# Encoder layer on 8 cores: projections of the recurrence a turn ahead, halvings on transposed affinities, two more weight slots at the start of the experts

### What is the reference?

```python
def gla_chunkwise(q, k, v, log_f):            # per head and direction, chunks of 64 tokens
    bcum = jnp.cumsum(log_f, axis=3)
    q_in = q * jnp.exp(bcum)
    k_in = k * jnp.exp(-bcum)
    k_out = k * jnp.exp(b_last - bcum)
    att = jnp.where(mask, jnp.einsum('bhnck,bhnsk->bhncs', q_in, k_in), 0.0)
    o_intra = jnp.einsum('bhncs,bhnsv->bhncv', att, v)
    delta = jnp.einsum('bhnck,bhncv->nbhkv', k_out, v)
...
    _, S_prev = lax.scan(step, S0, (decay, delta))        # S = d * S + delta
    o_inter = jnp.einsum('bhnck,nbhkv->bhncv', q_in, S_prev)

def expert_choice_moe(h, w_router, w_gate, w_up, w_down):
    cap = EC_FACTOR * L // N_EXPERTS                      # 256
    aff = jax.nn.softmax(jnp.einsum('bld,de->ble', h, w_router), axis=-1)
    gates, idx = lax.top_k(jnp.swapaxes(aff, 1, 2), cap)
    xs = jax.vmap(lambda hb, ib: hb[ib])(h, idx)
    a = jax.nn.silu(jnp.einsum('becd,edf->becf', xs, w_gate)) * jnp.einsum('becd,edf->becf', xs, w_up)
    y = jnp.einsum('becf,efd->becd', a, w_down) * gates[..., None]
    return scatter-add of y to the tokens idx
```

### What does the change do?

1. Recurrence: every even turn has two gate pieces and one query piece (before: two gate pieces, and in half of the even turns two query pieces). TensorE makes the two gate pieces in the odd turn ahead, one inside (between the scores and the state products) and one behind the state products; the query piece it makes inside the even turn. ScalarE takes them where it did. VectorE adds the output of block k-1 straight behind the states of block k, not at the end of its turn.
2. Router: the affinities are transposed once, so that a partition holds one (token block, expert) and the columns 128 tokens. The mask is one instruction that also sums its row; a product with one column and a 0/1 matrix adds up the eight partitions of each expert in both halves. `mid` and `low` are kept by steps with one column each. The final mask is transposed back. The iota table is loaded at the start of this stage and not behind it.
3. Experts: steps 5 and 6 have slots of their own in space that is used for other things later, and seven steps are loaded in the router's stage.
4. Semaphores of the four LayerNorms are shared; their order is the same.

```diff
@@ -666,9 +668,11 @@
             if k % 2 == 0 and 0 <= k + 4 < NB:
                 for n in (k + 4, k + 5):
                     out.append(("f", hb(n)[0], hb(n)[1], hb(n)[3]))
-                if (k + 4) % 8 == 0 or (k + 2) % 8 == 0:
-                    h, b = ((k + 4) // 8, 0) if (k + 4) % 8 == 0 else ((k + 2) // 8, 2)
-                    out += [("q", h, 0, b), ("q", h, 0, b + 1)]
+                h, b = divmod(k + 6, 8)
+                if k == -4:
+                    out.append(("q", 0, 0, 0))
+                if h < 4:
+                    out.append(("q", h, 0, b // 2))
             if k >= NB - 2:
                 n = 5 * (k - NB + 2)
                 out += [("g", i // 4, 0, i % 4) for i in range(n, 16 if k == NB else n + 5)]
...
@@ -683,6 +687,20 @@
             if p[0:3] not in SLICES:
                 SLICES.append(p[0:3])
         SLAST = [max(n for n, (_, p) in enumerate(PIECES) if p[0:3] == s) for s in SLICES]
+        def turn_emits(k):
+            n0 = PFIRST.get(k, 0)
+            here = list(range(n0, n0 + len(turn_pieces(k))))
+            if k == -4 or k >= NB - 2:
+                return here[:1], here[1:]
+            if k % 2 == 0:
+                return here[2:], []
+            n1 = PFIRST.get(k + 1, 0)
+            ahead = list(range(n1, n1 + len(turn_pieces(k + 1)))) if k + 1 < NB - 2 else []
+            return ahead[:1], ahead[1:2]
         PIDX = {p: n for n, (_, p) in enumerate(PIECES)}
         PBANK = (0, 1, 4)
...
@@ -832,12 +850,12 @@
                 if 0 <= k + 1 < NB:
                     turn_k_pe(pe, k + 1)
                     scores_hg_pe(pe, k + 1)
-                mine = range(PFIRST.get(k, 0), PFIRST.get(k, 0) + len(turn_pieces(k)))
-                for n in mine[:1]:
+                inner, outer = turn_emits(k)
+                for n in inner:
                     piece_pe(pe, n)
                 if 0 <= k + 1 < NB:
                     pairs_pe(pe, k + 1)
-                for n in mine[1:]:
+                for n in outer:
                     piece_pe(pe, n)
             for n in range(16):
...
@@ -1012,14 +1030,14 @@
                         dve.tensor_copy(vh[3][:, tc, :], ps4((2, 3, 5, 6)[tc % 4])[:, 3, :]).then_inc(s_vv, 1)
                 if 0 <= k < NB:
                     states_dve(dve, k)
+                if k >= 1:
+                    out_hg_dve(dve, k - 1)
                 if 0 <= k + 2 < NB:
                     in_dve(dve, k + 2)
                 if 0 <= k + 1 < NB:
                     mask_dve(dve, k + 1)
                 if 0 <= k + 3 < NB:
                     scan_dve(dve, k + 3)
-                if k >= 1:
-                    out_hg_dve(dve, k - 1)
             for n in range(16):
                 dst = tbs(catT[:, n // 4, :], n % 4)
                 dve.wait_ge(s_na, 2 * n + 2)
...
@@ -1401,18 +1419,20 @@
         loTM, hiTM, mgTM = smallp[:, 0:256], smallp[:, 256:512], smallp[:, 512:768]
         acc = acc_t[:, :].rearrange("p (a c) -> p a c", c=1024)
         rhs4 = Fb(4224, 1024).rearrange("p (a f) -> p a f", f=4)
         aff, pos = Fb(2048, 256), Fb(2304, 256)
         mx, rs = Fb(2560, 16), Fb(2576, 16)
-        low, low2, mid, hit = Fb(2592, 16), Fb(2608, 16), Fb(2624, 16), Fb(2640, 16)
-        cnt = Fb(2656, 16)
         mask, tri = rmask_t[:, 0:256], rmask_t[:, 256:384]
+        affT, maskT, grp = Fb(3072, 256), Fb(3328, 256), Fb(3584, 128)
+        low, mid, hit, won, cnt = Fb(3712, 1), Fb(3713, 1), Fb(3714, 1), Fb(3715, 1), Fb(3716, 1)
         s_tri, s_acc = sem("tri_loaded"), sem("h2_back")
         s_rex, s_rv, s_bis, s_cnt = sem("router_exp"), sem("router_vector"), sem("bisect_vector"), sem("bisect_counts")
         s_pos, s_rix = sem("choice_positions"), sem("choice_columns")
+        s_aft, s_afc, s_grp = sem("choice_transposed"), sem("affinities_stored"), sem("group_matrix_loaded")
         def te(t):
             return t.rearrange("p (a e) -> p a e", e=16)
...
@@ -1424,6 +1444,8 @@
             return c[:, :, None].broadcast_to([128, 16, 16])
         def rt_sp(sp):
+            sp.dma_start(out=grp, in_=c_grp).then_inc(s_grp, 16)
+            sp.dma_start(out=Fb(0, 2048), in_=c_iota).then_inc(s_iota, 16)
             for i in range(2):
                 sp.wait_ge(s_h2s[i], 128)
...
@@ -1436,11 +1458,20 @@
                 pool.wait_ge(s_h2s[i], 128)
         def rt_pe(pe):
+            pe.wait_ge(s_rv, 5)
+            for h in range(2):
+                ins = pe.transpose(ps[3][:, 128 * h:128 * h + 128], aff[:, 128 * h:128 * h + 128], ident)
+            ins.then_inc(s_aft, 1)
+            pe.wait_ge(s_grp, 16)
             for it in range(NITER):
-                pe.wait_ge(s_bis, 5 * it + 2)
-                pe.matmul(ps[it % 2][:, 0:256], onesR, mask, start=True, stop=True).then_inc(s_cnt, 1)
+                pe.wait_ge(s_bis, 5 * it + 3)
+                pe.matmul(ps[it % 2][:, 0:1], grp, cnt, start=True, stop=True).then_inc(s_cnt, 1)
             pe.wait_ge(s_rv, 6)
+            for h in range(2):
+                ins = pe.transpose(ps[3][:, 128 * h:128 * h + 128], maskT[:, 128 * h:128 * h + 128], ident)
+            ins.then_inc(s_aft, 1)
+            pe.wait_ge(s_rv, 7)
             pe.wait_ge(s_tri, 16)
             pe.matmul(ps[2][:, 0:256], tri, mask, start=True, stop=False)
             for d in range(1, 16):
...
@@ -1465,30 +1496,32 @@
             dve.reciprocal(rs, rs).then_inc(s_rv, 1)
             dve.wait_ge(s_rv, 4)
             dve.tensor_tensor(te(aff), te(aff), per_token(rs), ALU.mult).then_inc(s_rv, 1)
-            lows = [low, low2]
-            dve.memset(lows[0], 0.0)
             dve.memset(mid, 0.5).then_inc(s_bis, 1)
-            dve.wait_ge(s_rv, 5)
+            dve.memset(low, 0.0).then_inc(s_bis, 1)
+            dve.wait_ge(s_aft, 1)
+            dve.tensor_copy(affT, ps[3][:, 0:256]).then_inc(s_afc, 1)
+            dve.wait_ge(s_afc, 1)
             for it in range(NITER):
                 half, n = 2.0 ** -(it + 1), 5 * it
-                lo, nxt = lows[it % 2], lows[(it + 1) % 2]
+                total = ps[it % 2][:, 0:1]
                 dve.wait_ge(s_bis, n + 1)
-                dve.tensor_tensor(te(mask), te(aff), per_expert(mid), ALU.is_ge).then_inc(s_bis, 1)
+                dve.tensor_scalar(maskT, affT, mid, 0.0, ALU.is_ge, ALU.add, accum_out=cnt).then_inc(s_bis, 1)
                 dve.wait_ge(s_cnt, it + 1)
-                dve.reduce_sum(cnt, ps[it % 2][:, 0:256].rearrange("p (a e) -> p e a", e=16), axis=AX.X).then_inc(s_bis, 1)
-                dve.wait_ge(s_bis, n + 3)
-                dve.scalar_tensor_tensor(hit, cnt, float(CAP), mid, ALU.is_ge, ALU.mult).then_inc(s_bis, 1)
+                dve.tensor_scalar(hit, total, float(CAP), half, ALU.is_ge, ALU.mult).then_inc(s_bis, 1)
+                dve.scalar_tensor_tensor(won, total, float(CAP), mid, ALU.is_ge, ALU.mult).then_inc(s_bis, 1)
                 dve.wait_ge(s_bis, n + 4)
-                dve.tensor_tensor(nxt, lo, hit, ALU.max).then_inc(s_bis, 1)
-                if it + 1 < NITER:
-                    dve.wait_ge(s_bis, n + 5)
-                    dve.tensor_scalar(mid, nxt, half / 2, None, ALU.add).then_inc(s_bis, 1)
-            dve.wait_ge(s_bis, 5 * NITER)
-            dve.tensor_tensor(te(mask), te(aff), per_expert(lows[NITER % 2]), ALU.is_ge).then_inc(s_rv, 1)
+                dve.scalar_tensor_tensor(mid, mid, -half / 2, hit, ALU.add, ALU.add).then_inc(s_bis, 1)
+                dve.wait_ge(s_bis, n + 5)
+                dve.tensor_tensor(low, low, won, ALU.max).then_inc(s_bis, 1)
+            dve.wait_ge(s_bis, 5 * NITER + 2)
+            dve.tensor_scalar(maskT, affT, low, None, ALU.is_ge).then_inc(s_rv, 1)
+            dve.wait_ge(s_aft, 2)
+            dve.tensor_copy(mask, ps[3][:, 0:256]).then_inc(s_rv, 1)
             r4 = [rhs4[:, :, f] for f in range(4)]
             maskf = mask.bitcast(F32)
-            dve.wait_ge(s_rv, 6)
+            dve.wait_ge(s_rv, 7)
             dve.tensor_tensor(mgTM, aff, maskf, ALU.mult).then_inc(s_rix, 1)
             dve.wait_ge(s_pos, 1)
             dve.tensor_tensor(pos, ps[2][:, 0:256], maskf, ALU.mult).then_inc(s_rix, 1)
...
@@ -1508,20 +1541,23 @@
         NS = 5
         xs3 = [RB[:, i * 2048:(i + 1) * 2048].rearrange("p (j c) -> p j c", c=256) for i in range(2)]
         cd3 = RB[:, 4096:6144].rearrange("p (a c) -> p a c", c=1024)
         sel = [RB[:, 6144 + i * 256:6400 + i * 256].rearrange("p (a t) -> p a t", t=128) for i in range(2)]
-        actT = [RB[:, 6656 + i * 256:6912 + i * 256] for i in range(2)]
-        ring = [Rb(i * 3072, 3072) for i in range(4)] + [RB[:, 7168:10240]]
-        wgu_b = [r[:, 0:2048].rearrange("p (h j c) -> p h j c", h=2, c=128) for r in ring]
-        wd_b = [r[:, 2048:3072] for r in ring]
+        actT = [RB[:, 14848 + i * 256:15104 + i * 256] for i in range(2)]
+        ring = [Rb(i * 3072, 3072) for i in range(4)] + [RB[:, 7168:10240], RB[:, 4096:7168]]
```

(87 more changed lines are left out.)

### Where does the old version spend its time?

One profiled execution on the slowest core, in us unless ns is written; L12 is line 12 of the kernel. 1 busy time (PEld: TensorE's weight loads), 2 busy tenths in 40 slices (PEclk: granted clock), 3 DMA queues, 4 the chain that ended last, 5 costly groups with the idle time before them and its releaser, 6 DMA issues.

```text
span 2781.9 us, 39621 instructions; the slowest of 8 cores (2764.4 to 2781.9 us)
## 1 busy us (share of the span) xinstructions
PE 2310.5 (83%) x12119; PEld 1846.7 (66%) x12119; DVE 1390.1 (50%) x2556; ACT 904.7 (33%) x1563; POOL 468.3 (17%) x764
## 2 busy tenths in 40 slices
PE   5789998878778879999348898988898999888883
PEld 4644444447767668778337787777787788777761
DVE  5446677635655354246431444444443444444458
ACT  5357777644554445433001111111111111111113
POOL 0000000002332200000002222222222222222214
PEclk9989999878777779999559999999999999999995
DMA  6110000020000223211619999999999999999963
GB/s 210 36 23 12 12 16 4 1 74 8 24 23 16 76 69 99 78 61 69 235 68 308 336 337 335 336 336 336 338 337 334 339 337 338 339 339 335 337 225 121
DMA packets 101586, 504.85 MB, mean 181 GB/s; under 512 B 13173, under 2 KB 14090, under 8 KB 66698
## 3 DMA queue, kind: packets, MB, share of 16 engines
q0 software_dynamic: 87840, 459.68, 51.7%
q1 hardware_dynamic: 13546, 42.64, 4.6%
HBM read 483.40 MB, written 16.78 MB: 180 GB/s over the span
## 4 chain that ended last, share of the span: by engine, by line
PE 56%; DMA 19%; DVE 12%; issue 6%; ACT 4%; POOL 1%; DVEq 1%; SPq 1%; PEld 0%; ACTq 0%; PEldq 0%; POOLq 0%
DMA SR<-w_gate_up 12%; PE psum L1591 10%; PE psum L373 8%; PE psum L1618 5%; PE psum L466 5%; DMA RB<-w_gate_up 5%; PE psum L1073 4%; PE psum L453 3%; PE psum L439 3%; DVE acc L1714 3%; PE psum L1604 3%; PE psum L1567 2%; PE psum L1578 1%; PE psum L222 1%; ACT SR L545 1%
## 5 line engine op out<-in xcount | busy, mean ns | idle before, releaser
L1591 PE MATMUL psum<-RB,SR 128*128 128x256 f32 x3280 | 453.0, 293 | 53.4 <-DMA SR<-w_gate_up 52.4
L1591 PEld LDWEIGHTS psum<-RB,SR 128*128 128x128 f32 x3280 | 428.1, 199 | 86.4 <-issue 80.3
L1700 DVE TENSOR_TENSOR RB<-sgt,psum 128x256 fp32r<-128x256 f32 x256 | 107.8, 421 | 648.9 <-ACT sgt L1653 620.2
L1653 ACT ACTIVATE sgt<-psum 128x256 f32<-128x256 f32 x256 | 98.8, 386 | 890.5 <-PE psum L1591 890.5
L1714 DVE TENSOR_TENSOR acc<-acc,psum 128x512 f32<-128x512 f32 x480 | 307.2, 681 | 1.3 <-PE psum L1618 1.1
L545 ACT ACTIVATE SR<-psum 128x1024 fp32r<-128x1024 f32 x256 | 259.6, 1027 | 115.1 <-PE psum L453 99.1
L1618 PE MATMUL psum<-RB 128*128 128x512 f32 x960 | 269.5, 403 | 11.4 <-DVE RB L1707 11.0
L373 PE MATMUL psum<-RA,SR 128*128 128x512 f32 x896 | 244.8, 429 | 13.9 <-DMA SR<-w_hg 8.5
L1545 POOL DMA_DIRECT2D SR<-w_down x205 | 109.1, 532 | 722.4 <-PE psum L1604 700.3
L1604 PE MATMUL psum<-SR,RB 128*128 128x512 f32 x820 | 221.0, 391 | 0.8 <-DVE RB L1700 0.8
L373 PEld LDWEIGHTS psum<-RA,SR 128*128 128x128 f32 x896 | 185.5, 211 | 54.2 <-issue 14.9
(11 more groups left out here) (275 smaller groups left out, 3426.5 us busy)
## 6 DMA issues: line engine op xcount, KB each, us to landing
SR<-w_gate_up POOLq DMA_DIRECT2D x205, 1024.0 KB
SR<-w_down POOLq DMA_DIRECT2D x205, 512.0 KB
RB<-w_gate_up POOLq DMA_DIRECT2D x51, 1024.0 KB
RB<-w_down POOLq DMA_DIRECT2D x51, 512.0 KB
x<-x SPq DMA_DIRECT2D x16, 512.0 KB, 4.8
SR<-w_hg POOLq DMA_DIRECT2D x16, 512.0 KB, 4.0
kvw<-w_kv POOLq DMA_DIRECT2D x16, 512.0 KB, 3.6
h<-wos SPq DMA_DIRECT2D x16, 512.0 KB, 2.6
```

The costliest lines, as they stand in the source:

```text
L1591: ins = pe.matmul(ps[4 + f % 2][:, h * 256:(h + 1) * 256], wgu_b[i][:, h, j, :], xs3[ex % 2][:, j, :], start=j == 0, stop=j == 7)
```

### How fast was the old version?

| | before |
|---|---|
| time, median of three runs | 2803.7 us (2797.68 to 2895.27) |
| the profiled execution: time, span of its slowest core | 2783.5 us, 2781.9 us |
| TensorE, VectorE, ScalarE, GpSimd busy over the span | 83%, 50%, 33%, 17% |
| DMA over the span | 504.85 MB, mean 181 GB/s |
| recurrence, eight turns from 786.6 to 861.5 us: TensorE, VectorE, ScalarE busy; granted clock | 59.7, 44.0, 39.2 us of 74.9; 0.73 |
| 1340 to 1426 us (router): TensorE, VectorE busy; granted clock; DMA | 21.1, 44.1 us of 86; 0.50; 172 GB/s |
| 1426 to 1464 us (lists, first gather, first product): granted clock; DMA | 0.52; 125 GB/s |
| 1490 to 2650 us (experts): TensorE busy; granted clock; DMA | 1027 us of 1160; 0.97; 337 GB/s |

### What did the forecast say?

The recurrence was taken as bound by a loop of waits over all engines, the experts by DMA. Savings of 50 + 22 - 3 + 5 + 9 = 83 us gave 2721 us, stated as 2725 us, range 2695 to 2760 us.

### What happened to the run time?

Faster: a run takes 4.4% less time than it did.

| | before | after |
|---|---|---|
| time, median | 2800.7 us | 2675.9 us |
| ratio, 95% interval | | 0.9555 (0.9532 to 0.9579) |
| profiled execution: time, span of its slowest core | 2783.5, 2781.9 us | 2675.4, 2673.8 us |

The kernel is 4.5% faster, 125 us of the median. It was run a second time beside the kernel before, on another occasion: 2666.8 us against 2784.9 us, ratio 0.9578 (0.9555 to 0.9601), 118 us. Medians here are of all runs and ratios of the fast runs alone, since in some executions one die is slow, whatever the kernel. The table places the difference. Its times are between the first or last starts of instructions in both kernels, in us, on core 1 and core 4.

A forecast was written before the change was run, and what follows sets the result against it.

The forecast's parts named there:

- the three places of the gain: Whole kernel: recurrence 50 us, router 22 us less 3 us plus 5 us for the iota load, experts' weights 9 us.
- one term of the sum: Recurrence: 3.3 us less in some 15 pairs of turns, 50 us of the 83 us forecast.
- The step that failed: Recurrence: a pair costs at most what a two-projection pair costs now, likely about 15.3 us, 3.3 us less.
- The price before: Recurrence before the change: eight turns take about 75 us, a pair of turns 18.6 us on average.
- The two-projection pair: Recurrence before: 16.1 us from a turn with two projections to the next block, taken as the most a changed pair should cost.
- The forecast's rival: Recurrence: thin-spread TensorE work stays at 1.2 GHz, a pair at 18 us; about 20 us gained, 2783 us; within 2% 0.16.
- The add: Recurrence: VectorE frees the output bank before its long run of work; counted within the pair's price of about 15.3 us.
- The router: Router stage: halvings save 22 us, transpose-and-copy pairs give back about 3 us, the iota load leaves the path, 4.75 us.
- A halving: Router: 2.60 us, all serial, falls to an estimated 1.8 us by the summed mask; 28 times 0.8 us is 22 us.
- The weights: Experts, bound by DMA: seven steps instead of five loaded when the first slot is freed; 2 times 4.7 is 9 us less.
- That DMA had room late in the router: Late router stage: DMA moves 1 GB/s, so further weights loaded there are free.

### Why was the prediction wrong: the recurrence gained 78 us, not 50?

The forecast was 2725 us, 2695 to 2760 us; the measured time is 2675.9 us. The direction was right, and so were the three places of the gain; one term of the sum was too small. Most of the measured gain is the recurrence's: 78 to 81 us in the traces; with its part of the change alone the kernel took 2706.2 us against 2791.8 us. The stage meant below is the recurrence's 32 turns, from their first to their last state product.

**The step that failed: a pair of turns costs about 15.3 us after the change, 3.3 us less than before.** It was read from the kernel before: a pair with two projections took 16.1 us there, one with four 22.1 us, eight turns gave 18.6 us on average, and the shorter pair was taken nearly as the floor. Measured, the 32 turns take 192 to 195 us, 12.2 us a pair, against 272.9 us or 17.1 us a pair before: 4.9 us less. The price before was too high too, because the first and last turns are shorter than the eight that were averaged, and that hid a part of the miss: 15.3 us against 17.1 us would have been only some 29 us in 16 pairs. The two-projection pair was no floor, because it carried both things that the change removes: ScalarE's wait for projections and TensorE's low clock.

- *Main cause: where TensorE makes the projections.* With two gate projections made a turn ahead and one query projection in each even turn, and nothing else changed, the stage takes 200.5 us instead of 272.9 us: 72 of the 78 us gained there, and the whole kernel is at 0.9727 (0.9704 to 0.9751) of the time before. Before, ScalarE waited 3.6 us in every pair for the first projection, and VectorE behind it 3.5 us for the exponentials, 34.6 us in a stretch of 180 us. With the projections alone moved, ScalarE does not wait for them in this stretch, and VectorE's wait is 5.5 us.
- *About half of it is to be had by TensorE's clock alone, which the sum left out.* Before, the odd turns had no projection and left gaps in TensorE's work. Behind one of 2.83 us the granted clock was 0.50, which is 1.2 GHz, up to the next projection, and that took 3.40 us where others took 1.9 us; over the stretch the clock was 0.73 of 2.4 GHz, and a state product took 390 ns in the median. A kernel that fills the odd turns with the same two projections as waste, and makes them again in the even turn, ran at 1.00 and took 236.1 us in the stage, 37 us less, although TensorE's projections were busy for 40 us more. The page "TensorE: Matmul & The Clock Gate" of the Trainium skill, section "HAM oscillation — how this bites in real kernels", tells the like for waits on transfers: such a wait between bursts of products puts TensorE back to the low clock, and the next burst starts slow. This trace agrees, with waits for ScalarE in the place of transfers: 0.73 with the gaps in the odd turns and 1.00 without. The two causes do not add up neatly: a faster projection also shortens ScalarE's wait (from 3.6 to 1.8 us a pair in the kernel with waste).
- *The forecast's rival had the sign of the clock wrong.* It said that projections spread thin would run at 1.2 GHz all through. The even spread raised the clock, 0.73 to 0.91 over 660 to 840 us, as the wasted projections in the gaps did (1.00).
- *The add.* VectorE's add of the output put straight behind the states gives 14 us in the stage alone (272.9 to 258.5 us) and 6 us on top of the projections ahead (200.5 to 194.8 us). The forecast had it in the pair's price without a figure of its own.

**The router: right.** A halving was forecast at 1.8 us instead of 2.60 and takes 1.85 us. With 28 of them, 3 us given back for the transposes and 4.75 us saved by the iota load, 24 us were forecast and 23 to 24 us measured from the router's first load to the first list.

**The weights: right, seen in one of two executions.** Two steps of 4.7 us fewer behind the first product were to give 9 us. In the repeated run the experts' phase is 8 to 11 us shorter than before, and 8 to 9 us shorter than in the changed kernel with its ring of five slots put back; in the time of the whole kernel so small a term is not clear of noise (0.9578 and 0.9593). In the first execution the DMA moved 331 to 333 GB/s instead of 337 GB/s, and the phase was 2 to 7 us longer than before. That DMA had room late in the router (1 GB/s) is true, and in the first execution it was used up: 339 GB/s there, and on one core the first list started when the residual was back, 1 us later than elsewhere.

**What stays open.** In the repeated run the three parts give 110 to 116 us on the two cores read, of 118 us between the medians. In the first comparison they give 97 to 101 us, with the experts 2 to 7 us slower, of 125 us. The rest is not located; the unchanged stages up to the recurrence vary from 594 to 620 us between executions and cores. Open too are what lowered the DMA rate in one execution, and how the 72 us divide between the query projections spread over all even turns and the gate projections made ahead, since the two were only run together.

### What carries over to other kernels?

When work of one engine can be moved into another's idle turn, price the pair of turns from the new chain (table loads, exponentials, scan, states), and not from the best pair seen before: that pair may carry the same wait and the same low clock. Where the granted clock in a stage is well under 1, closing TensorE's gaps is worth a term of its own; a kernel with wasted products in the gaps measures it in one run. A transfer rate in one execution can be 1.5% off, as much as a small term of the sum, so a term of that size wants a second run.

### What did the runs show of the hardware that was not expected?

Wasted products paid for themselves: 240 more products of 512 columns, and the kernel is 1.5% faster (0.9854, 0.9833 to 0.9876), with the granted clock at 1.00 instead of 0.73 in the stage. The DMA rate of all eight cores in the experts was 331 to 333 GB/s in one execution of the changed kernel and 336 to 337 GB/s in another, with the same DMA share of 1.05. A masked sum over 256 columns costs VectorE 0.48 us and 0.08 us for the read of the sum, against 0.42 us for the plain mask.
